# A weight slab of the second mixing stage, cast and subtracted by transfers

## What was changed

Slab b+7 of the second mixing stage no longer passes through `raw`. GpSimd issues two half transfers from HBM that cast straight into `w_hi`; ScalarE writes minus `w_hi` to `w_lo`; GpSimd issues two half transfers that add the float32 weights from HBM onto `w_lo`, waits for them, counts `lo_split` up, and then goes on to the root of the LayerNorm. SyncE leaves the slab's load out, VectorE its subtraction. VectorE splits b+8 and b+9 after v is made, where it split b+8 in the statistics before.

```diff
--- before.py
+++ after.py
@@ -67,6 +67,9 @@
         gated0.append(gated0[-1] + gated_of[kind])
     TOTAL = base[-1]
 
+
+
+    CAST = base[4] + 7
 
     order = []
     for k, (kind, *_) in enumerate(stages):
@@ -270,6 +273,8 @@
         mask_ready = sem("mask_ready")
         spatial_cut = sem("spatial_cut")
         low_made = sem("low_made")
+        low_landed = sem("low_landed")
+        cast_landed = sem("cast_landed")
         spatial_turned = sem("spatial_turned")
         v_ready = sem("v_ready")
         gu_ready = sem("gu_ready")
@@ -453,7 +458,7 @@
                     sp.wait_ge(slab_used, b)
                     sp.dma_start(spatial_w, sgu_w[0].rearrange("h s t -> s h t"))\
                         .then_inc(spatial_landed, 16)
-                    for j in range(1, 4):
+                    for j in range(1, 3):
                         load_in(b + 4 + j, sgu_w_in[0], j * WIDTH)
                     for j in range(4):
                         load_out(b + 8 + j, sgu_w_out[0], slice(2 * j, 2 * j + 2))
@@ -584,6 +589,23 @@
                     pool.affine_select(out=spatial_w, in_=spatial_w, compare_op=ALU.is_ge, fill=0.0, base=0,
                                        pattern=[[0, HEADS], [-1, P]], channel_multiplier=1)\
                         .then_inc(mask_ready, 1)
+                    n = CAST
+                    src = sgu_w_in[0].rearrange("(c p) n -> p c n", p=P)[:, :, 3 * WIDTH:4 * WIDTH]
+                    hi = w_hi[:, n % RING, :].rearrange("p (c n) -> p c n", n=WIDTH)
+                    lo = w_lo[:, n % RING, :].rearrange("p (c n) -> p c n", n=WIDTH)
+                    halves = slice(0, KD // 2), slice(KD // 2, KD)
+                    pool.wait_ge(slab_used, n - RING + 1)
+                    pool.wait_ge(lo_split, n - RAW + 1)
+                    for c in halves:
+                        pool.dma_start(hi[:, c], src[:, c]).then_inc(cast_landed, 16)
+                    pool.wait_ge(cast_landed, 32)
+                    pool.engine_nop().then_inc(raw_landed[n % RAW], 32)
+                    pool.wait_ge(hi_split, n + 1)
+                    for c in halves:
+                        pool.dma_start(lo[:, c], src[:, c], accum_op=ALU.add).then_inc(low_landed, 16)
+                    pool.wait_ge(low_landed, 32)
+                    pool.wait_ge(lo_split, n)
+                    pool.engine_nop().then_inc(lo_split, 1)
                     root(0, TT)
 
 
@@ -601,6 +623,10 @@
                 act.wait_ge(raw_landed[n % RAW], at(32 * (n // RAW + 1), 32 * RING // RAW, i))
                 if n >= RING:
                     act.wait_ge(slab_used, at(n - RING + 1, RING, i))
+                if n == CAST:
+                    act.activation(w_lo[:, n % RING, :], w_hi[:, n % RING, :].bitcast(F32), ACT.Copy, scale=-1.0)\
+                        .then_inc(hi_split, 1)
+                    return
                 act.activation(w_hi[:, n % RING, :], raw[:, n % RAW, :], ACT.Copy).then_inc(hi_split, 1)
 
             def split_to(n):
@@ -1270,13 +1296,13 @@
                         for t in range(TT):
                             dve.wait_ge((ga_free, ub_free)[t], f + j + 1)
                             s = own(dve.bn_stats(stats[:, t, j, :], xs[:, t, j * WIDE:(j + 1) * WIDE]))
-                            split_to(b + (4, 6, 8, 8)[2 * j + t])
+                            split_to(b + (4, 6, 6, 6)[2 * j + t])
                             if (j, t) == (0, 1):
                                 dve.wait_ge(mask_ready, 1)
                                 dve.transpose(spatial_blocks.rearrange("p b h j -> p h b j"),
                                               spatial_w.rearrange("p h (i b) -> p h b i", b=4))\
                                     .then_inc(spatial_cut, 1)
-                                split_to(b + 7)
+                                split_to(b + 6)
                     dve.wait_ge(dve_step, s)
                     for t in range(TT):
                         s = own(dve.bn_aggr(mv[:, t, :], stats[:, t, :, :].rearrange("p a b -> p (a b)")))
@@ -1290,6 +1316,8 @@
                         dve.wait_ge(dve_step, s - 1 + t)
                         dve.scalar_tensor_tensor(out=xs[:, t, :], in0=xs[:, t, :], scalar=rstd[:, t:t + 1],
                                                  in1=ln_b, op0=ALU.mult, op1=ALU.add).then_inc(v_ready, 1)
+                    dve.wait_ge(lo_split, CAST + 1)
+                    nxt = CAST + 1
                     split_to(b + 9)
                     for half in range(2):
                         for j in (2 * half, 2 * half + 1):
```

## The computation

```python
def sgu_mixer(xn, w_in, ln_g, ln_b, w_s, b_s, w_out):
    bsz, t_len, _ = xn.shape
    z = jax.nn.gelu(xn @ w_in, approximate=False)
    u, v = jnp.split(z, 2, axis=-1)
    v = layer_norm(v, ln_g, ln_b)
    v = v.reshape(bsz, t_len // CHUNK, CHUNK, SGU_HEADS, SGU_HC)
    mask = jnp.tril(jnp.ones((CHUNK, CHUNK), dtype=w_s.dtype))
    w_masked = w_s * mask
    v = jnp.einsum('hst,bnthc->bnshc', w_masked, v) + b_s.T[None, None, :, :, None]
    v = v.reshape(bsz, t_len, SGU_CH)
    return (u * v) @ w_out

# reference(), for i in 0, 1:
        x = x + 0.5 * swiglu_ffn(rms_norm(x, ffn1_norm[i]), ffn1_w_in[i], ffn1_w_out[i])
        xn = rms_norm(x, mix_norm[i])
        ...                       # i = 0: pooling and convolution mixer; i = 1: y = sgu_mixer(xn, ...)
        x = x + y
        x = x + 0.5 * swiglu_ffn(rms_norm(x, ffn2_norm[i]), ffn2_w_in[i], ffn2_w_out[i])
    return rms_norm(x, final_norm)
```

## Where the time went without the edit

| | value |
|---|---|
| time, median of 2 runs | 887.48 us (887.25 to 887.7) |
| span of the profiled execution | 886.7 us |
| TensorE busy, share of the span | 879.4 us, 99% |
| VectorE busy | 564.5 us, 64% |
| ScalarE busy | 421.7 us, 48% |
| GpSimd busy | 78.3 us, 9% |
| granted TensorE clock, all 40 slices | 9 tenths or more of full speed |
| DMA, mean rate | 205 GB/s |
| chain that ended last | TensorE 99% |
| second mixing stage's first product | 627.85 us |
| products of slabs b+6, b+7 end; spatial(0) starts | 667.8, 675.4; 667.9 us |

### Its profile

One profiled execution on the slowest core, in us unless ns is written; L12 is line 12 of the kernel. 1 busy time (PEld: TensorE's weight loads), 2 busy tenths in 40 slices (PEclk: granted clock), 3 DMA queues, 4 the chain that ended last, 5 costly groups with the idle time before them and its releaser, 6 DMA issues.

```text
span 886.7 us, 11328 instructions
## 1 busy us (share of the span) xinstructions
PE 879.4 (99%) x4102; PEld 735.1 (83%) x4102; DVE 564.5 (64%) x598; ACT 421.7 (48%) x471; POOL 78.3 (9%) x70
## 2 busy tenths in 40 slices
PE   9999999999999999999999999999999999999997
PEld 8888888889888888888888888888899888888886
DVE  5875565658966766556577556555687666655643
ACT  7644453538845634345345444343663445434432
POOL 1000000428820000000020000000300000000000
PEclk9999999999999999999999999999999999999999
DMA  8987567555254875776728756746575368675722
GB/s 284 289 260 244 195 199 252 165 178 192 71 189 138 290 237 184 243 241 216 240 84 296 255 187 212 240 168 210 187 286 169 117 196 270 223 235 164 243 67 83
DMA packets 152812, 181.74 MB, mean 205 GB/s; under 512 B 8205, under 2 KB 137257, under 8 KB 152776
## 3 DMA queue, kind: packets, MB, share of 16 engines
q1 hardware_dynamic: 152184, 180.72, 62.3%
q10 hardware_dynamic: 592, 0.53, 0.2%
HBM read 168.11 MB, written 1.05 MB: 191 GB/s over the span
## 4 chain that ended last, share of the span: by engine, by line
PE 99%; DVE 0%; ACT 0%; POOL 0%; issue 0%; POOLq 0%; DVEq 0%
PE acc L1322 11%; PE acc L1324 11%; PE acc L1323 11%; PE ga L1322 11%; PE ga L1324 10%; PE ub L1324 10%; PE ga L1323 10%; PE ub L1323 10%; PE ub L1322 10%; PE tp L1396 1%; PE ga L1592 1%; PE ga L1509 1%; PE tp L1679 0%; PE ub L1626 0%; PE tp L1605 0%; PE tp L1616 0%
## 5 line engine op out<-in xcount | busy, mean ns | idle before, releaser
L915 DVE TENSOR_TENSOR w_lo<-raw,w_hi 128x2048 fp32r<-128x2048 f32 x143 | 324.6, 2293 | 67.7 <-ACT w_hi L604 67.6
L604 ACT ACTIVATE w_hi<-raw 128x2048 fp32r<-128x2048 f32 x151 | 284.6, 1908 | 20.5 <-DMA raw<-in_ffn_w_in_dram 17.2
L1322 PE MATMUL acc<-w_hi,act_hi 128*128 128x512 f32 x416 | 163.1, 392 | 0.0
L1324 PE MATMUL acc<-w_hi,act_lo 128*128 128x512 f32 x416 | 161.8, 389 | 0.0
L1323 PE MATMUL acc<-w_lo,act_hi 128*128 128x512 f32 x416 | 161.7, 389 | 0.0
L1322 PE MATMUL ga<-w_hi,xn_hi 128*128 128x512 f32 x384 | 150.8, 393 | 0.1
L1324 PE MATMUL ga<-w_hi,xn_lo 128*128 128x512 f32 x384 | 149.5, 389 | 0.0
L1322 PE MATMUL ub<-w_hi,xn_hi 128*128 128x512 f32 x384 | 149.5, 389 | 0.0
L1323 PE MATMUL ga<-w_lo,xn_hi 128*128 128x512 f32 x384 | 149.5, 389 | 0.0
L1323 PE MATMUL ub<-w_lo,xn_hi 128*128 128x512 f32 x384 | 149.5, 389 | 0.0
L1324 PE MATMUL ub<-w_hi,xn_lo 128*128 128x512 f32 x384 | 149.5, 389 | 0.0
(11 more groups left out here) (173 smaller groups left out, 677.3 us busy)
## 6 DMA issues: line engine op xcount, KB each, us to landing
raw<-in_ffn_w_in_dram SPq DMA_DIRECT2D x172, 512.0 KB, 5.1
raw<-in_ffn_w_out_dram SPq DMA_DIRECT2D x88, 512.0 KB, 4.0
xs<-xs SPq DMA_DIRECT2D x176, 64.0 KB, 2.1
raw<-in_sgu_w_in_dram SPq DMA_DIRECT2D x16, 512.0 KB, 4.8
raw<-in_ab_w_in_dram SPq DMA_DIRECT2D x12, 512.0 KB, 5.0
raw<-in_ab_w_out_dram SPq DMA_DIRECT2D x8, 512.0 KB, 3.7
raw<-in_sgu_w_out_dram SPq DMA_DIRECT2D x8, 512.0 KB, 4.2
raw<-in_ffn_w_in_dram SPq DMA_DIRECT2D x8, 256.0 KB, 5.5
```

The costliest lines, as they stand in the source:

```text
L604: act.activation(w_hi[:, n % RING, :], raw[:, n % RAW, :], ACT.Copy).then_inc(hi_split, 1)
L915: dve.tensor_tensor(w_lo[:, n % RING, :], raw[:, n % RAW, :], w_hi[:, n % RING, :].bitcast(F32), ALU.subtract).then_inc(lo_split, 1)
L1322: pe.matmul(dst, s_hi, m_hi, start=start, stop=False)
L1324: return pe.matmul(dst, s_lo, m_hi, start=False, stop=stop)
```

## A guess before measuring

The prediction took TensorE, busy 99% of the span, as the bound, so only its added waits cost time: 887.5 + 3.4 us for the turned spatial weights = 890.9, predicted as 891 us, range 887.4 to 898.

## On the chip

Run time went up by 0.96%.

The kernel after took 896.28 us (896.27 and 896.29 in two runs) against 887.48 us before (887.25 and 887.7): ratio 1.0096, 95% interval [1.0079, 1.0113]. It is 8.8 us slower. The interval lies clear of 1 and under 2%. The profiled execution took 896.29 us and its span is 894.5 us, against 886.7 us before.

The account below looks back on a forecast made before the run.

Parts of the forecast that it names:

- the side of the 2%: Whole kernel: within 2% of the time before, chance 0.95; slower by over 2% 0.04, faster by over 2% 0.01.
- TensorE bounds the kernel: Second mixing stage: TensorE, busy 99% of the span, never waits, so the change costs exactly what it makes TensorE wait.
- The cast was put at 7 us: Slab b+7: the two casting halves, issued no earlier than 642.2 us, take 7 us, estimated from a plain half slab's 4.4.
- The adding transfers were put at 8 us: Slab b+7: after the 1.9 us negative copy, the two adding halves take 8 us, ending about 659.5 us.
- The LayerNorm root behind the slab: GpSimd: the root after the slab, 0.5 us, plus 5 us of operations end at 665.1, before TensorE's need at 667.9.
- The turned weights behind the load of b+10: Before the spatial products: turning transfers, issued behind b+10's split, end about 671.3; TensorE wants them at 667.9, waits 3.4 us.
- Later waits should overlap this one: After TensorE's 3.4 us wait for the turned weights: later waits overlap it, so nothing further is added.

## Review

### Why the prediction was right in direction and range, and where it missed

The forecast was a cost of 3.4 us, 891 us in all, in a range of 887.4 to 898 us. The measured cost is 8.8 us, more than twice that. The direction and the side of the 2% are right; the range holds the time because it was wide upwards.

**The main cause.** The slab's low part comes by two transfers in series with a copy between them, and is counted 12 us later than VectorE had it: at 664.9 us instead of 652.9. Loads and splits of later slabs wait on this count of finished low parts. TensorE does not wait for this slab. It waits for work that stands behind the slab in the order of ScalarE: 2.9 us for a GELU queued behind the landing of the cast, 4.0 us for the turned spatial weights, issued behind the split of slab b+10, whose load waits on the same counter. With all four transfers taken out and every other reordering kept, the kernel took 887.80 us against 887.64 before (ratio 1.0003, interval 0.9993 to 1.0013). With only the casting transfer it took 890.52, with only the adding one 894.51, with both 896.28. That the four transfers cost the time is shown by these runs; the path through ScalarE's order is read from the trace.

**TensorE bounds the kernel, so the change costs what TensorE waits.** Held: its busy time went from 879.4 to 880.3 us, and two new waits and slow products behind one of them make 8.6 of the 8.8 us.

**The cast was put at 7 us.** This is the step that failed most: it took 12.2 us. A plain half slab's 4.4 us was the row it was scaled from, but the cast started at 642 us, just before SyncE's loads of b+8 and b+9 (issued from 644.1). With the cast issued 2.3 us earlier it landed in 7.5 us. The cause is likely the sharing with these loads, but 12.2 us is not a fixed price: issued within 0.8 us of that moment in three of the edited kernels, the cast took 9.5, 10.6 and 12.6 us. The Trainium skill, page "DMA: Bandwidth & Descriptors", section "Issuing engines are not separate DMA queues", says that transfers of all issuing engines run on the same 16 DMA engines and interleave. The trace agrees: between 644 and 656 us SyncE's queue moved 2.1 MB and GpSimd's 1.0 MB, and between 646 and 650 us the DMA engines were busy 93% of the time at 285 GB/s.

**The adding transfers were put at 8 us.** They took 8.6 in the kernel after: right. With the four turning transfers in flight beside them they took 11.1 and 12.6 us. The forecast had the low part at 659.5 us and it came at 664.9; 5.2 of these 5.4 us are the cast. Together the two pairs took 20.8 us and not 15, and the time came 5.4 us over the forecast; where they took 16.0 us, in the traced execution with the cast issued earlier, the time was 889.62 us.

**The LayerNorm root behind the slab was called hidden.** It was not hidden, only covered: v was ready at 670.6 where TensorE was free at 670.2, behind the longer wait for the turned weights. With the turning transfers moved ahead, TensorE waited for v, 2.4 us in two pieces, in an execution of 896.78 us, and the median of that kernel was 900.09 us.

**The turned weights behind the load of b+10 were to cost 3.4 us.** The mechanism is right, and 4.0 us is close, but by errors that cancel. The forecast put the landing of slab b+10 near 665 us, while its end of the turning at 671.3 is that landing at 664.1 plus 2.8 and 4.4 us. Slab b+10 landed at 669.4, 5.3 us behind 664.1. The turning transfers took 4.7 us from there and not 7.2: the last was issued 2.0 us behind the first, and each landed 2.7 us after its issue and not 4.4. And TensorE came to the products at 670.2 and not at 667.9, held up by the 2.9 us wait before, in an execution that was 0.9 us ahead in this stage.

**Two terms were left out.** One is that same wait: ScalarE took its instructions in the program's order here, so its wait of 6.4 us for the cast held back the GELU behind it, and TensorE with it, 2.9 us. The other is TensorE's clock: behind the 4.0 us wait 16 products took 3.5 us instead of 1.8, at a granted clock of 0.50 between 674 and 675 us. The Trainium skill, page "TensorE: Matmul & The Clock Gate", Part 1, says that the gate knows only half and full rate; the traces agree, with 0.50 (1.2 GHz) here and behind a 6.0 us wait in the kernel with the adding transfer alone, where it lasted from 673 to 679 us.

**"Later waits should overlap this one"** held in the kernel after: none followed. But taking single waits away bought nothing here, as others took their place. With the turning transfers ahead, the last GELU of v ahead of the copy and the root ahead of the adding transfers, all at once, the kernel still took 895.48 us, for ScalarE then stood 13.5 us for slab b+10 and TensorE 4.7 us for it. Moving the moment itself did help: with the cast issued 2.3 us earlier the kernel took 892.85 us, 3.4 us less.

**What stays open.** Runs of the kernel with the cast issued earlier fall in two groups, 889.2 to 890.1 and 892.9 to 894.8 us, and only one of the faster group has a trace. The kernel with the turning transfers ahead has a trace of its fastest execution only, 896.78 us, and not of the three at 899.9 to 901.0. And no run held the count back without the transfers: that they cost by being late, and not by their presence, rests on the kernel after, where the load of slab b+10 took its usual 4.4 us once it was issued, and on the cast issued earlier.

### What to carry to other kernels

Price a change that moves a producer to slow transfers by the moment at which its result is counted, and then follow every queue that stands behind that moment, not only the consumer: here the consumer never waited, and the load three slabs on, a GELU and four small transfers did. When several conditions hang on one late moment (here v at 670.6 us and the turned weights at 674.1), taking one away may buy nothing; move the common moment, here by issuing the first transfer earlier, or leave the slab where it was. Look at the granted clock behind a TensorE wait, and add the slow products there to its price.

### What the runs showed of the hardware

- An adding transfer from HBM onto SBUF kept the DMA engines full at little more than half the rate of plain loads. From 659 to 664 us of the kernel after, hardly anything but the adding transfers ran, and the DMA engines moved 183 GB/s, against 330 GB/s from 650 to 654 us with cast and plain loads mixed:

```profile
650.00:654.00 4.00, 4.00 (x35) 4.00 (x34) 0.00 (x0) 0.00 (x0) 0.00 (x0) 1.00 0.84 330
659.00:664.00 5.00, 5.00 (x44) 5.00 (x43) 0.50 (x4) 1.61 (x2) 0.00 (x0) 1.00 1.18 183
```

- Small transfers within SBUF and adding transfers slowed each other: four of 128 KB landed after a median 2.7 us when issued later than the adding ones and after 6.8 and 6.9 us beside them, and the adding pair took 11.1 and 12.6 us there, against 8.5 to 8.9 us in the three traces without them beside it.
- Two half transfers that cast a slab took 9.5 to 12.6 us in four traces in which they were issued between 642.0 and 642.7 us, and 7.5 us issued at 639.6.
- A TensorE wait of 2.9 us left the granted clock at 1.00; waits of 4.0, 4.7 and 6.0 us were each followed by stretches with a granted clock of 0.50, at a cost of about 1.7 us in the first case. But so were two short waits, of 1.8 and 0.6 us with two products between them.
- Launches of four of the edited kernels with these transfers spread by 3.6 to 5.6 us, of the fifth by 1.7 us; the kernel before spread by 1.3 us over 16 launches, the edit without the transfers by 1.8 us over 10. Why is not known.
